# A hybrid decoder layer on one core: the input projection streamed in four passes instead of two, and expert slots of two choices for 64 tokens

## The chip, the cores and the metric

One of the eight cores of a Trainium2 chip runs the whole program. The metric is the device time of one execution, in microseconds; three runs of the kernel before gave 3634.85, 3635.07 and 3640.01 us, median 3635.07 us. The trace of one execution is read below.

## The reference

One layer of inference for 1024 prompt tokens and 32 sample tokens (8 sequences of 4, each with 2048 past positions in a paged cache), all in 32-bit floats. Cut to what is computed:

```python
qa, ka, va, qi, ki, wi, qr, kr, vr, gr = split_cols(rms_norm(h) @ w_in)      # 1024 x 3400
# rotary on qa, ka, qi, ki (first 16 of 64 dims) and on qr, kr (all 128)
sc  = sum_h wi[h] * relu(qi[h] @ ki.T);  sel = top_k(sc, 256)                  # token indexer
att = softmax(qa @ ka[sel].T) @ va[sel]                                        # 8 heads of 64, 2 of k/v
ret = group_norm(retention(qr, kr, vr)) * silu(gr)                             # 4 heads of 128, chunks of 128
h   = h + concat(att, ret) @ w_out
x   = rms_norm(h) ;  q = x @ w_q                                               # 8 heads x 2 halves of 64
v1, i1 = top_k(q1 @ keys1.T, 16);  v2, i2 = top_k(q2 @ keys2.T, 16)
sv, e  = top_k(v1[:, None] + v2[None, :], 16)                                  # of 128 * 128 experts
y   = sum_j softmax(sv)[j] * gelu(u[e[j]] . x) * v[e[j]]                       # 8 * 16 = 128 choices a token
out = rms_norm(h + y)
```

Keys, values, indexer keys and retention states are outputs too.

## The kernel before

**Tiles.** The tokens are nine tiles: 0 to 7 are 128 prompt tokens each, tile 8 (`SAMPLE`) is the 32 sample tokens. Each tile goes through a projection, a *front* (indexer scores, retention, top-k, attention, up to the transposed mix), a *back* (w_out, norm, expert queries, key match, choice of experts) and its *units* (the expert stage).

**Projection.** w_in is cut into 14 column pieces of 256 (one of 72), streamed as 1 MB loads through three buffers `wch`. It is streamed twice: once for tiles 0 and 1, once for tiles 2 to 8 (`FIRST`, `project_steps`). A piece of a tile is eight accumulating matmuls (L917, each two on the chip, since operands are 32 bits), a copy by ScalarE (ACT, L1726), the rotary on VectorE (DVE, L1321 to L1326) and a store to `h_scratch` in DRAM; tile 0's stays in `Hb`. A tile's front begins with the load of its row block back from `h_scratch`.

**Expert stage.** For each of a tile's 128 choices, one *slot*: GpSimd (POOL, L1924) gathers by an indirect DMA one row of 8 KB (u and v of one expert) for each of the 128 tokens, 1 MB, into one of eight places of `ring`; DVE multiplies the u half with the token's normed x and sums it (L1577); ACT makes gelu, coefficient and a diagonal matrix `diag` of the coefficients (L1834, L1837, L1844); TensorE (PE, L1099) multiplies diag with the v half, and adds into `yacc`, the accumulator of 128 tokens by 1024, in PSUM. A *unit* is two slots. Tile 8 packs four choices of 32 tokens into one slot and has 32 slots; there are 1056 slots in all. A place of the ring is free when PE has used it (`row_used`).

**One memory for two phases.** The ring lies where the projection has its streamed pieces, transposed x, rotary tables and staging buffers (`weights` from column 16384 on). So POOL's first gather waits until all tiles are projected and stored (L1929 to L1933), besides the choice of tile 0's experts (`chosen`).

**Order.** `make_schedule` is a planner in Python. It walks through the steps with assumed costs, keeps a clock for PE and DVE and picks at each turn, of the steps that can start first, the one with the earliest due time. Fronts, backs and units have due times 400 us a tile apart (`PERIOD`); the projection of tiles 2 to 8 fills PE where nothing else is ready. The list that comes out is the order of every engine's and every queue's instructions; at run time each engine goes through its part in that order and waits on semaphores. SyncE (SP) issues all plain DMAs in that order as well. PSUM has four short banks given out in turn, two long ones and the two of `yacc`.

**Norm weights.** For each tile the 1024 weights of the FFN norm, and later those of the final norm, are loaded over all 128 partitions into `nw` (512 KB), and multiplied by DVE (L1493, L1585).

Of the kernel before, what the change touches and what calls it, by code (L numbers as in the profile page):

```python
# [24 lines left out]
P = 128  # L25
# [12 lines left out]
FIRST = 2  # L38
HCS = 5
HA, HD, KVH = 8, 64, 2  # L40
# [17 lines left out]
BLK = 16  # L58
SL = PAST + NS
# [3 lines left out]
def constants():  # L63
# [26 lines left out]
    main = np.zeros((P, 280), f)  # L90
# [6 lines left out]
    main[:, 278] = np.arange(P) >= HD  # L97
    dec = np.concatenate([md.reshape(P, -1), qd.reshape(P, -1)], 1)
# [21 lines left out]
def claims(what, t, part):  # L120
# [40 lines left out]
    elif what == "sprobs":  # L161
        names.append(("spT",) + part)
    elif what == "mixT":
        names += [("mixT", t, g) for g in range(2)]
    elif what == "nT":
        names += [("nT", t, g) for g in range(2)]
    elif what == "keys":
        names.append(("keys", t, part))
    return names

def freed_later(name):
# [14 lines left out]
    if kind == "smask":  # L187
        return ("smasked", TILES, name[1:])
    return None
# [101 lines left out]
def back_steps(t):  # L291
# [3 lines left out]
    for j in range(CHUNKS):  # L295
        steps.append(Step("out", t, j, "P", 1.8, 1 if j in (0, 4) else 0, 0.4))
        if j % 4 == 3:
            steps.append(Step("add", t, j // 4, "D", 0.8, 1, 4.0 if j == 3 else 0.3))
    steps += [Step("norm", t, 0, "D", 5.5, 0, 0.3), Step("nT", t, 0, "P", 2.6, 1, 1.8)]
# [10 lines left out]
def project_steps():  # L310

    steps, late = [], None
    for n in range(PIECES):
        for t in range(FIRST, TILES + 1):
            steps.append(Step("piece", t, n, "P", 3.5 if n != 5 else 1.7, 0, 0.7))
# [42 lines left out]
PERIOD, LEAD, LAST, ROW, LATENCY, NEAR = 400.0, 150.0, 1.3, 2.62, 3.4, 0.4  # L358

def make_schedule():
# [7 lines left out]
    s = [("rows", 0, 0), ("rows", 1, 0)]  # L369
    for n in range(PIECES):  # L370
# [7 lines left out]
        if n + 2 <= TILES:  # L378
            s.append(("rows", n + 2, 0))
# [6 lines left out]
    project, projected = Stream(project_steps(), 1e5, PERIOD), []  # L386
    project.due = [1e5 if e.on == "P" else -1e6 for e in project.steps]
    rows_at = 0.0
    chosen, keyed, mixed, seeded, finished, kept = {}, {}, {}, {}, {}, {}
    weighed, summed = {}, {}  # L390
# [20 lines left out]

    def candidates():
        for kind, stream in heads():
# [3 lines left out]
            names = (claimed + claims(*e.entry))[max(len(claimed) - 4, 0):]  # L417
            if any(freed_later(name) not in listed and freed_later(name) for name in names[:-4]):
# [5 lines left out]
            if what == "load" and t:  # L424
# [19 lines left out]
        if t in kept and (t + 1 in seeded or t == TILES):  # L444
            yield "D", kept[t], -1e8, "finish"
# [1608 lines left out]
```

## Time and profile before

| | |
|---|---|
| median of three runs | 3635.07 us (3634.85 to 3640.01) |
| profiled execution, first to last instruction | 3638.6 us; no other time of that execution is given, the span stands for it |
| first gather | 568.2 us after the start |
| busy, of the span | PE 87%, DVE 72%, ACT 35%, POOL 34% |
| DMA | 1256 MB, mean 345 GB/s |
| granted TensorE clock, mean | 0.954 of 2.4 GHz |

PE is TensorE's matmuls and PEld its weight loads; busy time of PE is the union of overlapping matmuls, so it says less of how full the array is than a start-to-start time. A DMA share of 1 means that all 16 engines of the core had packets all the time; sums of packet times can give 1.01.

### The profile page before, as it was taken

The page shows a single profiled execution, that of the slowest core. Times are in us where ns is not written, and L with a number is a line of the kernel's source. Part 1 is how long each engine was busy: PE and PEld are TensorE (multiplying, and loading weights), DVE is VectorE, ACT ScalarE, POOL GpSimd, SP SyncE. Part 2 cuts the span into 40 slices and gives each one's busy share as a digit, 9 for nine tenths or more (in the row PEclk, how much of TensorE's full clock was granted, in tenths as well). Part 3 has the DMA queues.
Part 4 walks back from the last instruction along what each step waited for, and adds up shares of the span by engine and source line. Part 5 has one row for each costly group of instructions (what it writes and reads, how often), then busy time and mean ns, then how long its engine had stood idle before and what let it go on. Part 6 is the DMA issues. An engine that isn't in the chain of part 4 may idle for free.

```text
span 3638.6 us, 34869 instructions
## 1 busy us (share of the span) xinstructions
PE 3151.5 (87%) x10559; PEld 1700.6 (47%) x10559; DVE 2630.1 (72%) x6430; ACT 1264.1 (35%) x3630; POOL 1250.0 (34%) x1084
## 2 busy tenths in 40 slices
PE   8999996887898789888987899789877869897976
PEld 7878784442354335434543454345433424343421
DVE  5237455869668888889888978998856998443655
ACT  3222112542444326432642264227232323332322
POOL 0000002444344434443454344344332333342442
PEclk9999998999999999999999999999989989998999
DMA  5432326999999999999999999999998788999998
GB/s 197 178 104 73 103 69 282 380 422 421 415 417 421 418 387 419 421 413 392 421 414 383 386 385 421 364 377 405 377 391 312 278 312 327 418 381 364 399 422 342
DMA packets 200523, 1256.38 MB, mean 345 GB/s; under 512 B 25488, under 2 KB 41008, under 8 KB 58608
## 3 DMA queue, kind: packets, MB, share of 16 engines
q0 software_dynamic: 155520, 1128.34, 76.2%
q1 hardware_dynamic: 44816, 125.82, 9.5%
q8 instruction: 85, 1.39, 0.2%
q14 instruction: 102, 0.84, 0.1%
HBM read 1232.69 MB, written 20.72 MB: 344 GB/s over the span
## 4 chain that ended last, share of the span: by engine, by line
PE 46%; DVE 26%; DMA 21%; ACT 4%; issue 2%; POOL 1%; SPq 0%; ACTq 0%; POOLq 0%; DVEq 0%
PE yacc L1099 22%; DMA weights<-in_uv,eid 20%; PE bank L917 11%; DVE weights L1577 10%; DVE kv L1440 5%; DVE tiny L1439 5%; PE bank L1062 3%; PE bank L1036 1%; PE bank L988 1%; PE bank L1012 1%; DVE weights L1284 1%; POOL weights L1924 1%; ACT diag L1844 1%; PE bank L1003 1%; PE bank L1078 1%
## 5 line engine op out<-in xcount | busy, mean ns | idle before, releaser
L1099 PE MATMUL yacc<-weights,diag 128*128 128x512 f32 (+1 forms) x4224 | 1999.6, 622 | 350.1 <-ACT diag L1844 349.2
L1924 POOL DMA_INDIRECT weights<-in_uv,eid x1056 | 1222.1, 1157 | 2242.3 <-PE yacc L1099 1603.1
L1577 DVE CUSTOM_DVE_ANT_0 weights<-weights,xn 128x1024 f32<-128x1024 f32 x1056 | 1272.5, 1224 | 678.5 <-DMA weights<-in_uv,eid 666.1
L1099 PEld LDWEIGHTS yacc<-weights,diag 128*128 128x128 f32 (+1 forms) x4224 | 797.4, 195 | 1437.4 <-issue 895.8
L1834 ACT ACTIVATE gl<-hv 128x2 f32<-128x2 f32 x528 | 107.3, 203 | 1619.4 <-DVE hv L1577 1618.4
L917 PE MATMUL bank<-weights 128*128 128x256 f32 (+2 forms) x1792 | 389.5, 377 | 0.0
L1844 ACT ACTIVATE diag<-main,coef 128x128 f32<-128x128 f32 x1024 | 356.3, 394 | 31.7 <-PE yacc L1099 15.2
L917 PEld LDWEIGHTS bank<-weights 128*128 128x128 f32 (+1 forms) x1792 | 316.1, 184 | 64.2 <-issue 8.6
L1837 ACT ACTIVATE coef<-gl,gate 128x1 f32<-128x1 f32 x1056 | 253.3, 287 | 17.3
L1439 DVE MAX8 tiny<-kv 128x8 f32<-128x384 f32 (+6 forms) x224 | 244.9, 1093 | 2.5
L1440 DVE MATCH_REPLACE8 kv<-tiny,kv 128x384 f32<-128x384 f32 (+6 forms) x224 | 241.6, 1079 | 0.0
L1726 ACT ACTIVATE weights<-bank,rx 128x256 f32<-128x256 f32 (+2 forms) x112 | 51.8, 462 | 340.8 <-PE bank L917 340.8
L1062 PEld LDWEIGHTS bank<-weights 128*128 128x128 f32 x1152 | 137.0, 197 | 16.8 <-issue 12.2
L1036 PE MATMUL bank<-weights 128*128 128x512 f32 (+1 forms) x288 | 134.6, 606 | 7.8 <-DVE h L1485 7.8
L1062 PE MATMUL bank<-weights 128*128 128x128 f32 (+1 forms) x1152 | 138.3, 281 | 3.2 <-ACT weights L1796 3.2
L1510 DVE FIND_INDEX8 weights<-weights 128x8 uint32<-128x128 f32 (+1 forms) x396 | 109.1, 288 | 0.0
L1321 DVE TENSOR_TENSOR diag<-weights 128x32 f32<-128x32 f32 (+6 forms) x80 | 18.1, 226 | 124.5 <-ACT weights L1726 123.5
L1506 DVE MAX8 weights<-weights 128x8 f32<-128x128 f32 (+1 forms) x396 | 96.2, 284 | 2.2 <-ACT weights L1820 0.8
L1036 PEld LDWEIGHTS bank<-weights 128*128 128x128 f32 (+1 forms) x288 | 52.6, 185 | 79.5 <-issue 79.2
L1577 DVE DVE_READ_ACCUMULATOR2_ANT hv<- 128x1 f32 x1056 | 86.2, 82 | 0.0
L988 PEld LDWEIGHTS bank<-kv,mid 128*128 128x128 f32 x576 | 73.8, 192 | 25.8 <-issue 23.8
L1834 ACT ACT_TABLE_LOAD x65 | 83.4, 1283 | 1.1
(245 smaller groups left out, 2210.2 us busy)
## 6 DMA issues: line engine op xcount, KB each, us to landing
weights<-in_w_out SPq DMA_DIRECT2D x72, 512.0 KB, 8.5
weights<-in_w_in SPq DMA_DIRECT2D x26, 1024.0 KB, 5.0
weights<-in_uv,eid POOLq DMA_INDIRECT x1056, 11.5
Hb<-h_scratch SPq DMA_DIRECT2D x7, 1700.0 KB, 10.6
h_scratch<-weights SPq DMA_DIRECT2D x91, 128.0 KB, 1.7
nw<-in_wffn SPq DMA_DIRECT2D x9, 512.0 KB, 8.1
nw<-in_wfin SPq DMA_DIRECT2D x9, 512.0 KB, 14.5
weights<-in_x_p SPq DMA_DIRECT2D x8, 512.0 KB, 3.7
```

The costliest lines, as they stand in the source:

```text
L917: mm = nc.tensor.matmul(b[0:R, 0:w], xT[t][:, k, 0:R], wch[j % 3][:, k * w:(k + 1) * w], start=(k == 0), stop=(k == KC - 1))
L988: mm = nc.tensor.matmul(o[:, g * HD:(g + 1) * HD], mid[:, m % 2, k * P:(k + 1) * P], vall[:, kt, HD * (g % 2):HD * (g % 2) + HD], start=(k ...
L1036: mm = nc.tensor.matmul(b[0:R, :], mixT[:, k, 0:R], wout_sb[i % 4][:, 512 * (k - k2):512 * (k - k2 + 1)], start=(k == 0), stop=(k == KC - 1))
L1062: mm = nc.tensor.matmul(b[:, (h % 4) * R:(h % 4 + 1) * R], wq_sb[:, k, h * P:(h + 1) * P], nT[:, k, 0:R], start=(k == 0), stop=(k == KC - 1))
L1099: mm = nc.tensor.matmul(yacc[0:W, 512 * j:512 * (j + 1)], diag[:, n % 4, 0:W], ring[:, n % RING, D + 512 * j:D + 512 * (j + 1)], start=Fal ...
L1439: link(V.max(tiny[0:R, 40:48], a))
L1440: link(V.match_replace(a, tiny[0:R, 40:48], a, CHOSEN))
L1577: ins = V.tensor_tensor_reduce(u, u, xn[:, t % 2, :], 1.0, 0.0, ALU.mult, ALU.add, hv[:, n % RING:n % RING + 1])
L1834: A.activation(gl[:, c:c + PAIR], hv[:, c:c + PAIR], ACT.Gelu).then_inc(gelu_ready, 1)
L1837: ins = A.activation(coef[:, c + s:c + s + 1], gl[:, c + s:c + s + 1], ACT.Copy, scale=gates[:, PAIR * k + s:PAIR * k + s + 1])
L1844: A.activation(diag[:, n % 4, 0:W], select[:, 0:W], ACT.Copy, scale=coef[:, n % RING:n % RING + 1]).then_inc(diag_ready, 1)
L1924: pool.indirect_dma_start(dst, None, table, bass.IndirectOffsetOnAxis(ap=ids, axis=0)).then_inc(s, 16)
```

## The change

1. w_in is streamed four times (`PASSES`): for tiles 0 and 1, as before; for 2 and 3 through the same buffers, as filler beside the chains of tiles 0 and 1; for 4 and 5 as steps at the head of tile 4's front; for 6 to 8 at the head of tile 6's front. The last two passes happen while gathers run: they use memory outside the ring (`Hb`, `spare`, `mid`, and a new `ahead`), and w_in comes in halves of 512 KB through six buffers. POOL's first gather waits for tiles 0 to 3 only.
2. A slot is two choices for 64 tokens: tokens 0 to 63 of a tile (even slots) or 64 to 127 (odd slots), each with two choices on the 128 partitions. `diag` is 128 x 64, and the product goes to 64 partitions of yacc, the lower or the upper half; the two slots of a unit are issued with the two halves next to each other. The normed x stands twice (`xp`), the other half of the partitions filled by a copying DMA (`pack`). The keys are matched in the same layout.
3. The norm weights come from columns in SBUF: PE spreads them over the partitions into two short banks (`wrow`, `frow`), and DVE reads them there. The loads of `nw` are gone; y is scaled in place and stored from `ykeep`.
4. Due times of the fronts are a list (`FRONT_DUE`), tile 0's back is due before tile 1's front, and sums are planned at 1.0 us a slot instead of 1.75.
```diff
+PASSES = [(0, 1), (2, 3), (4, 5), (6, 7, 8)]
+EARLY = 2
+WBUF = 6
...
+HALF = P // 2
...
-def project_steps():
+def project_steps(p):
+    tiles = PASSES[p]
+    steps = [Step("fetch", tiles[0], p, "", 0, 1, 9.0)] if p >= EARLY else []
+    for t in tiles[len(tiles) * (p < EARLY):]:
+        steps.append(Step("rows", t, 0, "P", 2.6, len(steps), 1.8))
+        steps.append(Step("scale", t, 0, "D", 5.0, len(steps), 0.3))
...
-PERIOD, LEAD, LAST, ROW, LATENCY, NEAR = 400.0, 150.0, 1.3, 2.62, 3.4, 0.4
+PERIOD, ROW, LATENCY, NEAR = 400.0, 2.62, 3.4, 0.4
+FRONT_DUE = [(-1200.0, -800.0), (-400.0, 0.0), (-150.0, 400.0), (400.0, 750.0), (700.0, 1200.0), (1200.0, 1550.0),
+             (1500.0, 2000.0), (2000.0, 2350.0), (2350.0, 2870.0)]
...
-    fronts = [Stream(front_steps(t), (t - 2) * PERIOD - LEAD, PERIOD if t < TILES else LAST * PERIOD) for t in range(TILES + 1)]
-    backs = [Stream(back_steps(t), (t - 1) * PERIOD, 0.9 * PERIOD) for t in range(TILES + 1)]
+        ahead = project_steps(PASS[t]) if PASS[t] >= EARLY and t == PASSES[PASS[t]][0] else []
+        fronts.append(Stream(ahead + front_steps(t), begins, ends - begins))
+    backs = [Stream(back_steps(t), (t - 1) * PERIOD if t else -2 * PERIOD, 0.9 * PERIOD) for t in range(TILES + 1)]
...
+    def column(t, s):
+        return HALF * (s % 2) + s // 2 if t < TILES else s
...
+            def load_half(p, h):
+                c0, w = COLS[h // 2]
+                dst, done, _ = half_buffer(p, h)
+                c = KC * c0 + h % 2 * 4 * w
+                sp.dma_start(dst[:, 0:4 * w], w_in[:, c:c + 4 * w]).then_inc(done, 16)
...
+                if what == "fetch":
+                    copied(sp, ("mixT", t - 1, 1))
+                    for u in PASSES[part]:
+                        load_x(u)
...
+                    if t == PASSES[PASS[t]][-1] and part + 3 < PIECES:
+                        filled(sp, ("proj", t, part))
+                        load_half(PASS[t], 2 * part + WBUF)
+                        load_half(PASS[t], 2 * part + WBUF + 1)
...
+                elif what == "pack":
+                    copied(sp, ("wffn", t, 1))
+                    if t < TILES:
+                        for g in range(2):
+                            here, there = slice(HALF * g, HALF * (g + 1)), slice(HALF * (1 - g), HALF * (2 - g))
+                            sp.dma_start(xp[there, t % 2, g, :], xp[here, t % 2, g, :]).then_inc(packed, 16)
...
+            def weight_rows(t, what, c0):
+                for j in range(2):
+                    b = claim((what, t, j))
+                    for k in range(4):
+                        col = colw[:, c0 + 4 * j + k:c0 + 4 * j + k + 1]
+                        mm = nc.tensor.matmul(b[:, k * P:(k + 1) * P], col.broadcast_to((P, P)), ident, start=True, stop=True)
+                    fill(mm, (what, t, j))
...
             def sums(t, k):
-                W = P if t < TILES else NS
-                for s in range(PAIR * k, PAIR * k + PAIR):
-                    n = SLOTS * t + s
-                    pe.wait_ge(diag_ready, n + 1)
-                    for j in range(2):
-                        mm = nc.tensor.matmul(yacc[0:W, 512 * j:512 * (j + 1)], diag[:, n % 4, 0:W],
+                W = HALF if t < TILES else NS
+                n0 = SLOTS * t + PAIR * k
+                pe.wait_ge(diag_ready, n0 + PAIR)
+                for j in range(2):
+                    for n in range(n0, n0 + PAIR):
+                        p0 = HALF * (n % 2) if t < TILES else 0
+                        mm = nc.tensor.matmul(yacc[p0:p0 + W, 512 * j:512 * (j + 1)], diag[:, n % 4, 0:W],
                                               ring[:, n % RING, D + 512 * j:D + 512 * (j + 1)],
                                               start=False, stop=False, skip_group_check=True)
...
                     if t == 0:
-                        pool.wait_ge(rotated, len(turned_at))
-                        copied(pool, ("proj", TILES, PIECES - 1))
+                        pool.wait_ge(rotated, ROTATED * EARLY_TILES[-1])
+                        copied(pool, ("proj", EARLY_TILES[-1], PIECES - 1))
...
-    nc = _bacc.Bacc("TRN2", target_bir_lowering=False, num_devices=1)
+    nc = _bacc.Bacc("TRN2", target_bir_lowering=False, num_devices=1, dynamic_dma_scratch_size=4096)
```

## Rows read from the trace of the kernel before

**Rows 1.** The page's 40 slices of the span, busy tenths of each.

```profile
PE   8999996887898789888987899789877869897976
DVE  5237455869668888889888978998856998443655
DMA  5432326999999999999999999999998788999998
```

**Rows 2.** Stretches before and after the first gather: length, busy us, PEclk, DMA, GB/s.

```profile
core 0: us, PE busy (x) PEld busy (x) DVE busy (x) ACT busy (x) POOL busy (x), PEclk, DMA share, GB/s
0.00:568.20 568.20, 540.06 (x2694) 445.23 (x2694) 270.81 (x1325) 122.54 (x330) 0.22 (x5) 0.98 0.34 117
568.20:3638.60 3070.40, 2611.48 (x7865) 1255.41 (x7865) 2359.34 (x5105) 1141.55 (x3300) 1249.75 (x1080) 0.95 0.95 387
```

**Rows 3.** The chain of waits, just before the first gather: start, us, what.

```profile
446.27 118.81 PE bank L917 x544
```

**Rows 4.** The timeline: DVE's last step of tile 0's choice of experts.

```profile
382.61 0.29 DVE L1567 TENSOR_TENSOR gate<-gate,tiny 128x128 f32<-128x128 f32 x1
```

**Rows 5.** Waits of POOL's gathers: total us, times, longest.

```profile
POOL weights L1924 <- PE yacc L1099: 1603.1, 864, 23.6
POOL weights L1924 <- issue: 639.2, 192, 567.7
```

**Rows 6.** Shorter stretches of the gathers' phase (columns of rows 2).

```profile
620.00:640.00 20.00, 1.18 (x2) 0.67 (x3) 19.10 (x47) 1.38 (x5) 0.00 (x0) 0.56 0.39 163
911.30:1251.80 340.50, 300.44 (x902) 147.48 (x901) 240.10 (x592) 140.71 (x403) 150.97 (x129) 0.98 1.01 418
1596.10:1951.00 354.90, 315.38 (x966) 161.60 (x965) 310.43 (x709) 146.78 (x411) 153.89 (x129) 0.96 0.99 406
1951.00:2316.30 365.30, 320.75 (x990) 162.39 (x989) 320.61 (x707) 150.02 (x411) 153.79 (x129) 0.96 0.96 390
2698.20:3163.80 465.60, 378.33 (x1144) 173.31 (x1145) 363.76 (x622) 141.39 (x413) 154.83 (x142) 0.90 0.84 328
2900.00:3000.00 100.00, 69.45 (x152) 28.09 (x151) 99.04 (x171) 28.65 (x88) 28.67 (x27) 0.87 0.75 293
3500.00:3600.00 100.00, 74.85 (x161) 22.60 (x160) 53.04 (x97) 25.70 (x98) 41.06 (x40) 0.98 1.01 421
```

**Rows 7.** Groups by line: busy us, mean ns, idle before.

```profile
L917 PE MATMUL bank<-weights 128*128 128x256 f32 (+2 forms) x1792 | 389.5, 377 | 0.0
L1321 DVE TENSOR_TENSOR diag<-weights 128x32 f32<-128x32 f32 (+6 forms) x80 | 18.1, 226 | 124.5 <-ACT weights L1726 123.5
```

**Rows 8.** Line 917 alone, from tile 0's front to its choice: PE, PEld, clock, DMA.

```profile
131.00:383.00 252.00, 183.96 (x854) 147.43 (x852) 0.97 0.27 91
```

**Rows 9.** DMA issues: count, KB each, us to landing.

```profile
weights<-in_w_out SPq DMA_DIRECT2D x72, 512.0 KB, 8.5
weights<-in_w_in SPq DMA_DIRECT2D x26, 1024.0 KB, 5.0
h_scratch<-weights SPq DMA_DIRECT2D x91, 128.0 KB, 1.7
nw<-in_wffn SPq DMA_DIRECT2D x9, 512.0 KB, 8.1
```

**Rows 10.** DMA queues: packets, MB, share of 16 engines over the span.

```profile
q0 software_dynamic: 155520, 1128.34, 76.2%
q1 hardware_dynamic: 44816, 125.82, 9.5%
```

**Rows 11.** The timeline of PE: one sample step in four strips, and a unit behind it.

```profile
2691.14 1.06 PE L1184 MATMUL bank<-mid,spare 128*32 128x512 f32 x8 [1.18 <-ACT mid L1872]
2692.14 3.70 PE L1099 MATMUL yacc<-weights,diag 128*128 128x512 f32 x8
```

More of the change, by code:

```diff
@@ L165, in claims @@
     elif what == "nT":
-        names += [("nT", t, g) for g in range(2)]
+        names += [("nT", t, h) for h in range(2 if t < TILES else 1)]
     elif what == "keys":
         names.append(("keys", t, part))
+    elif what == "wrow":
+        names += [("wffn", t, j) for j in range(2)]
+    elif what == "frow":
+        names += [("wfin", t, j) for j in range(2)]
     return names
@@ L188, in freed_later @@
         return ("smasked", TILES, name[1:])
+    if kind == "wffn":
+        return ("norm", name[1], 0)
+    if kind == "wfin":
+        return ("finish", name[1], 0)
     return None
@@ L307, in back_steps @@
     return steps
-def project_steps():
-    steps, late = [], None
+def project_steps(p):
[4 more added lines that the diff above has]
+        steps.append(Step("scale", t, 0, "D", 5.0, len(steps), 0.3))
+    late = None
     for n in range(PIECES):
-        for t in range(FIRST, TILES + 1):
-            steps.append(Step("piece", t, n, "P", 3.5 if n != 5 else 1.7, 0, 0.7))
+        for t in tiles:
+            steps.append(Step("piece", t, n, "P", 3.5 if n != 5 else 1.7, 0 if late else 1, 0.7))
             if late:
@@ L410, in heads, with blocked @@
             yield "project", project
+    def blocked(entry):
+        names = (claimed + claims(*entry))[max(len(claimed) - 4, 0):]
+        return any(freed_later(name) not in listed and freed_later(name) for name in names[:-4])
     def candidates():
@@ L416, in candidates @@
             ready = stream.ready()
-            names = (claimed + claims(*e.entry))[max(len(claimed) - 4, 0):]
-            if any(freed_later(name) not in listed and freed_later(name) for name in names[:-4]):
+            if blocked(e.entry):
                 continue
@@ L423, in candidates @@
                 ready = max(ready, keyed[t - 1])
-            if what == "load" and t:
+            if what in ("load", "fetch") and t:
                 if t > 1 and not projected:
@@ L479, in make_schedule @@
                 back += 1
+        elif kind == "frow":
+            t = len(rowed)
+            s.append(("frow", t, 0))
+            claimed += claims("frow", t, 0)
+            clock["P"] = start + 2.0
+            rowed[t] = clock["P"] + 0.3
         elif kind == "unit":
@@ L1807, in turn_norm @@
                 if t >= 2:
-                    act.wait_ge(y_scaled, t - 1)
-                keep(t, "nT", nT, 0)
-                keep(t, "nT", nT, 1)
+                    act.wait_ge(y_out, 16 * (t - 1))
+                n = min(rows(t), HALF)
+                for h in range(rows(t) // n):
+                    b = filled(act, ("nT", t, h))
+                    src = b[:, 0:KC * n].rearrange("p (k n) -> p k n", k=KC)
+                    release(A.activation(nT[:, :, n * h:n * (h + 1)], src, ACT.Copy), ("nT", t, h))
             def peer_queries(t, i):
@@ L1938, in unit @@
                         pool.wait_ge(row_used, n - RING + 1)
-                    gather(ring[:, n % RING, :], uv, eid[:, t % 2, s:s + 1], row_in[n % RING])
+                    c = column(t, s)
+                    gather(ring[:, n % RING, :], uv, eid[:, t % 2, c:c + 1], row_in[n % RING])
             def ik_page(b):
```

287 lines of the change are left out of this document (169 added, 118 removed).

## The prediction

> **What bounds the kernel now.** I read the 40 slices first, then the stretches, the waits, the chain, and last the groups by line. The reader is to see two phases in the slices [rows 1]: up to about 568 us the DMA engines are mostly idle, and after it they stand at 9 nearly to the end. The split at the first gather [rows 2] puts numbers on it: before it PE is busy 540 of 568 us with the DMA share at 0.34; after it the DMA share is 0.95 at 387 GB/s over 3070.4 us, PE 85%, DVE 77%. In the first phase PE is the bound: the last things before the first gather are 34 projection pieces in a row, 118.81 us [rows 3]. The gathers of tile 0 had been ready long before: its experts were chosen at 382.9 us [rows 4], and POOL waited for the second pass of w_in to leave the ring's memory [rows 5]. In the second phase POOL waits for rows to be freed by PE, 1603 us in all [rows 5]; that reads like a PE bound, but where the share is 1.01 (tile 1, and 3500 to 3600 us, at 418 and 421 GB/s [rows 6]) the DMA engines have nothing left to give, and a faster PE only moves POOL's wait. So the second phase is 0.95 x 3070.4 = 2917 us of DMA work, 2888 us at the full share of 1.01, plus 182 us lost (the two digits of the share make that good to 15 us either way). The largest single loss is 2698 to 3164 us: share 0.84 with DVE at 364 of 466 us, and 0.75 in a slice where DVE has 99 of 100 us [rows 6]. That is the sample tile's top-k on DVE, not PE.
>
> **Part 1: the first gather comes earlier.** The projection of eight tiles is 389.5 us of PE [rows 7], 48.7 us a tile. Five tiles (4 to 8) leave the phase before the gathers: 5 x 48.7 = 243 us, and 568 - 243 = 325 us if PE stays the bound there. Their ten transposes' copies, x loads and scales go as well; I cost that at nothing, since they lay beside PE. What is late next is tile 0's own choice of experts, 382.9 us before. Up to then PE did 184 us of pieces, 854 matmuls at 16 a piece or 53 pieces [rows 8], where tiles 2 and 3 need only 28; the 25 that go are some 88 us, in one queue with tile 0's chain, and their rotations leave DVE. In the new due times tile 0's back steps also stand ahead of tile 1's front. So the choice falls between 295 (all 88 us gained) and 383 us (none). I take 335 us for the first gather: a little over PE's own 325, and near the middle of the choice.
>
> **Part 2: what the gathers' phase gets.** Two more passes of w_in: two took 26 x 1024 KB and two small pieces [rows 9], so 27.3 MB. Stores of projected tiles: 91 x 128 KB were seven tiles, so 1.7 MB a tile and 7.2 MB for 4.25 tiles; with keys, values, x and rope 10.6 MB. The packing copies are 8 x 2 x 256 KB = 4.2 MB. Out go 18 loads of the norm weights, 512 KB each [rows 9]: 9.4 MB, replaced by small matmuls. With the first gather at 335 us, tile 1's eight w_out chunks of 512 KB [rows 9], residual and projected rows (6.5 MB) fall into the phase too. Net 27.3 + 10.6 + 4.2 - 9.4 + 6.5 = 39.2 MB. SyncE's queue moved 125.82 MB in 9.5% of the span, 364 GB/s [rows 10]: 108 us. So (2917 + 108)/1.01 = 2995 us is the floor of the phase. The Trainium skill ("DMA: Bandwidth & Descriptors", the section on the anatomy of one SWDGE DMA) gives a fit with 436 GB/s; no stretch here passes 422, and by the page's rate the floor would be some 100 us lower and the total about 3360. The measured 421 decides, and the sum keeps it.
>
> The smaller descriptor scratch (4096 bytes) I cost at nothing: 155520 packets [rows 10] over 1080 gathers are 144 each, nine on each of 16 engines, and eight slots keep 72 in flight. No row bounds it, so the range keeps an end for it.
>
> **Part 3: the halves.** A pair of slots is eight matmuls of 512 columns. On the full array these take 3.70 us [rows 11]. In the sample tile eight matmuls of the same length in four column strips take 1.06 us [rows 11], so matmuls that write different column strips of the array run beside each other. With two strips a pair costs four in a row, about 1.9 us. Over 512 pairs PE loses about 880 us of 2611, and gets 243 for the moved pieces and, as estimates, 100 for tile 1's chain and 30 for weight rows: about 2100 of 2995 us. PE stops being a bound, and hides the pieces. ACT's diag of 64 columns is at most as dear as that of 128. Keys are matched by twice as many matmuls, but two strips side by side; nothing.
>
> **Part 4: DVE.** It had 2359 us in the phase. Added: rotations of five tiles, six rows of 80 instructions like the one in [rows 7], 106 us for eight tiles, so 66; five scales, an estimate of 22; four half STTs in place of one in norm, 12 over eight tiles; tile 1's chain, an estimate of 70. That is 2530, 84% of 2995. Tiles 3 and 4 ran at 87 and 88% with DMA shares of 0.99 and 0.96 [rows 6], so DVE does not bind on average, but its order is fixed ahead: where a run of top-k rounds or a rotation that waits for PE stands ahead of a unit, landed rows wait. SyncE gets 14 x 2 half loads per pass, each behind a wait for a piece; queued behind it are stores, w_out chunks and the packing. These wait on PE's order, and six half buffers are three pieces ahead, so I cost them at nothing; if a load is late PE stands still with eight slots in flight, up to 20 us of DMA work.
>
> The other new waits: PE's sums ask for both diags of a pair at once, with pieces and fronts queued behind them; the two are neighbours on ACT, so nothing. DVE's first unit of a tile waits for the packing and ACT's copy of y for the store of the tile before; both were issued long ahead, nothing. The weight rows hold two of PE's four short banks until norm has read them, and front steps behind them wait: 17 times some 7 us of norm, at most 120 us of PE, which has the room.
>
> Losses: 182 before. Half of what lay outside the sample stretch (104) should go with PE's load, the 78 of the sample stretch stay: 130. Bounds: 0 (tile 1's share held throughout) and 260 (the sample stretch's loss twice, as DVE is fuller).
>
> **Sum.** 335 + 2995 + 130 = 3460 us against the span of 3638.6. The page gives no time around the span; the median of the runs shown is 3.5 us below it, so 3457 on the scale of the median, 4.9% faster.
>
> **Rivals.**
> - The start does not move past tile 0's old choice, and nothing of the losses goes: 383 + 2995 + 182 = 3560, median scale 3557. For it: that choice is a latency chain on DVE and PE. Against it: 53 pieces stood among its steps.
> - DVE decides the last third: the projection of tiles 6 to 8 comes in front of tile 6, so the fronts of 7 and 8 meet the back steps and units as at 2698 us, over two tile periods instead of one: 335 + 2995 + 260 = 3590, 3587 on the median's scale. For it: 99 of 100 us. Against it: the due times of fronts 7 and 8 are 100 to 150 us later, and DVE was half idle after 3164 us.
> - Everything overlaps: choice at 295, losses 50: 3340.
> - The other side: the two column halves do not run beside each other, because they add into the same columns of yacc with their own weights each. Then PE keeps 2611 and adds 243 + 100 + 30, 2984 us, and at the share of a dense tile period, 0.88 (321 of 365 [rows 6]), the phase is 3390 us: 335 + 3390 = 3725. It decides from 3300 us on, that is if PE has over 2900 us of work. For it: one accumulator. Against it: the four strips of [rows 11] share a bank as well.
> - The clock. In 620 to 640 us PE had 1.18 us of work and the granted clock was 0.56, mostly the lower level of 1.2 GHz; in 2900 to 3000 us with PE at 69% it was 0.87 [rows 6]. A PE with 70% of work could fall. It binds only below 2100/2995 = 0.70; at 0.56 throughout the phase would be 3750 and the total 4085. The Trainium skill ("TensorE: Matmul & The Clock Gate", on HAM oscillation) has PE throttled again between bursts that wait for DMA, which is what the pairs become; by the rows the clock comes back as PE fills, so little chance.
>
> **Chances.** Forecast 0.66, late start 0.12, DVE in the last third 0.11, everything overlaps 0.03, halves in series 0.06, clock 0.02. The range 3340 to 3600 takes in the bounds (295 and 383; losses 0 to 260) and leaves out the last two cases and tails of the others. Faster by over 0.2%, about what can be told from no change here (7 us): 0.90. Within it: 0.03. Slower: 0.07.
>
> **What would show it.** The first gather at about 335 us instead of 568; the DMA share over the rest near 0.97; a pair of slots on PE in about 1.9 us; PE's busy share near 70% and POOL's wait still put down to PE, since that is where a full ring shows; DVE at 84%. I am wrong if the pair still takes 3.7 us, if the first gather comes after 400 us, or if the share after it falls under 0.92, with DVE or pieces of w_in in the chain of waits where the gathers stand now.

## The result and the profile after

The change made the kernel slower: 3725.59 us median (3721.88 to 3728.41, 4 runs) beside 3634.97 us for the kernel before in the same job, ratio 1.0239 with a 95% interval of 1.0226 to 1.0252. Forecast were 3457 us. The profiled span is 3726.6 us.

First the slices of the new page, beside those of [rows 1], with the granted clock.

```profile
PE   8985766666889547857899736865776655666757
DVE  4346987898655897799664798699764999434355
PEclk9997877888989759968899968976878876888779
DMA  5636999999999979999999867997998776899698
```

The DMA engines come to 9 in the fifth slice instead of the eighth, as they were to. But the 9s have holes: one slice at 7, then groups like 867 and 776. Most of the holes lie under 9s of DVE, and shortly in front of the first two groups PE has 8 and 9 and DVE 4 to 6. One hole is of another kind, slice 38 (6), where DVE has 3: in 3500 to 3520 us PE is busy for 19.5 of 20 us, at a granted clock of 0.50, with the expert queries of the sample tile (L1166), and there POOL has its longest wait for PE, 31.5 us.

The same in stretches; columns as in [rows 2]: both sides of the first gather, two stretches in which w_in passes run beside gathers (tiles 4 and 5; 6 to 8), one behind each, one late one, and the tile periods that begin at the first gathers of tiles 6 and 7.

```profile
0.00:309.90 309.90, 253.49 (x1314) 217.06 (x1315) 144.50 (x669) 63.48 (x165) 0.20 (x4) 0.93 0.46 160
309.90:3726.60 3416.70, 2395.82 (x9727) 1052.17 (x9725) 2507.15 (x5795) 1136.22 (x3463) 1222.59 (x1080) 0.83 0.91 360
960.00:1201.00 241.00, 212.04 (x924) 127.38 (x923) 128.65 (x324) 63.29 (x230) 87.07 (x74) 0.94 1.01 413
1300.00:1400.00 100.00, 48.09 (x108) 10.62 (x108) 97.59 (x220) 19.39 (x68) 31.98 (x26) 0.57 0.75 274
1816.00:2075.00 259.00, 249.91 (x1188) 148.96 (x1188) 145.03 (x450) 69.32 (x238) 72.25 (x68) 0.99 0.93 366
2200.00:2300.00 100.00, 54.98 (x192) 19.99 (x190) 97.83 (x181) 38.50 (x92) 31.88 (x26) 0.70 0.67 251
2900.00:3000.00 100.00, 60.08 (x216) 18.19 (x214) 99.03 (x157) 28.81 (x92) 32.02 (x28) 0.80 0.75 296
2709.90:3209.10 499.20, 318.06 (x1261) 122.17 (x1261) 391.90 (x714) 132.95 (x413) 157.73 (x144) 0.78 0.80 310
3209.10:3619.50 410.40, 278.59 (x1075) 113.95 (x1075) 186.39 (x385) 111.31 (x376) 144.31 (x137) 0.78 0.88 357
```

The reader is to see an alternation. During the second late pass PE is full (250 of 259 us) and DVE at 56%: a pass stands at the head of a front, so in the order of the list that front's DVE work comes behind it. After the pass DVE is full (98 of 100 us) and PE and the DMA engines wait for it (0.67). No engine is full on average, yet in 95% of the stretches of 20 us in the phase one of PE, DVE and the DMA engines is at 90% or more. That was so before the change too; but then the DMA engines were in 81% of these stretches, now in 69%. The last two rows hold the sample tile's front and last 499 and 410 us; before the change the same two periods took 465.6 [rows 6] and 367 us.

What fills DVE behind the pass (groups of DVE in 2200 to 2300 us: busy us, mean ns, idle before):

```profile
L1690 DVE CUSTOM_DVE_ANT_0 weights<-weights,xp 128x1024 f32<-128x1024 f32 x28 | 33.2, 1222 | 0.5
L1548 DVE MATCH_REPLACE8 kv<-tiny,kv 128x896 f32<-128x896 f32 x17 | 18.3, 1076 | 0.0
L1547 DVE MAX8 tiny<-kv 128x8 f32<-128x896 f32 x16 | 17.5, 1092 | 0.3
```

The products of 28 slots in 100 us, where a full DMA stretch lets 40 gathers start [rows 6, the last], and between them the top-k rounds of tile 6, delayed by the pass.

More views answer to [rows 4], [rows 5] and [rows 11]: the last step of tile 0's choice, the waits of POOL's gathers, PE's timeline with one unit and one piece of a late pass, a unit where the clock is low, and the page's group of all of them.

```profile
308.72 0.29 DVE L1680 TENSOR_TENSOR gate<-gate,tiny 128x128 f32<-128x128 f32 x1
```

```profile
POOL weights L2044 <- PE yacc L1206: 1774.1, 442, 31.5
POOL weights L2044 <- DVE gate L1680: 309.5, 1, 309.5
```

```profile
1054.34 1.94 PE L1206 MATMUL yacc<-weights,diag 128*64 128x512 f32 x8
1056.21 3.72 PE L1005 MATMUL bank<-ahead,spare 128*128 128x256 f32 x16
1305.17 3.68 PE L1206 MATMUL yacc<-weights,diag 128*64 128x512 f32 x8 [4.66 <-ACT diag L1962]
```

```profile
L1206 PE MATMUL yacc<-weights,diag 128*64 128x512 f32 (+1 forms) x4224 | 1346.0, 759 | 817.4 <-ACT diag L1962 817.1
```

The first gather now waits for the choice and comes at 309.9 us. A pair of slots takes 1.94 us at a granted clock of 1.00 (1050 to 1060 us); at 0.50, the lower level (1305 to 1309 us), it takes 3.68 us, as much as a unit before. Over the phase the units are 1346 us of PE, 2.55 us each. Both steps did what the change says.

### The profile page after: what moved, and what is told of

Its sections match the earlier page's. It is cut to its first block, busy times and chain, and to the rows that moved or that the text cites. A ratio compares the mean times of both kernels' runs of the same rounds, so it can differ in the third digit from the quotient of the medians.

```text
span 3726.6 us, 36052 instructions
## 1 busy us (share of the span) xinstructions
PE 2649.3 (71%) x11039; PEld 1269.2 (34%) x11039; DVE 2651.6 (71%) x6464; ACT 1199.7 (32%) x3627; POOL 1222.8 (33%) x1084
## 4 chain that ended last, share of the span: by engine, by line
DVE 36%; DMA 26%; PE 25%; ACT 5%; issue 5%; POOL 3%; SPq 0%; DVEq 0%; ACTq 0%; POOLq 0%
DMA weights<-in_uv,eid 21%; DVE weights L1690 12%; PE bank L1005 9%; PE yacc L1206 8%; DVE kv L1548 6%; DVE tiny L1547 6%; POOL weights L2044 3%; PE bank L1166 2%; DVE weights L1623 2%; PE bank L1124 2%; DMA weights<-in_w_out 2%; DVE weights L1392 2%; DVE weights L1619 1%; DMA h_scratch<-spare 1%; DMA Hb<-in_w_in 1%
## 5 line engine op out<-in xcount | busy, mean ns | idle before, releaser
L1206 PE MATMUL yacc<-weights,diag 128*64 128x512 f32 (+1 forms) x4224 | 1346.0, 759 | 817.4 <-ACT diag L1962 817.1
L1690 DVE CUSTOM_DVE_ANT_0 weights<-weights,xp 128x1024 f32<-128x1024 f32 x1056 | 1270.9, 1224 | 735.7 <-DMA weights<-in_uv,eid 724.9
L1206 PEld LDWEIGHTS yacc<-weights,diag 128*64 128x64 f32 (+1 forms) x4224 | 314.7, 162 | 1666.4 <-ACT diag L1962 1137.0
L1962 ACT ACTIVATE diag<-main,coef 128x64 f32<-128x64 f32 x1024 | 300.4, 340 | 34.6 <-PE yacc L1206 18.6
L1005 PE MATMUL bank<-weights 128*128 128x256 f32 (+1 forms) x896 | 196.2, 379 | 1.1 <-DVE xp L1605 1.0
L1005 PEld LDWEIGHTS bank<-weights 128*128 128x128 f32 x896 | 167.6, 195 | 24.0 <-issue 1.7
L1166 PE MATMUL bank<-weights 128*128 128x128 f32 (+1 forms) x1152 | 149.9, 292 | 6.5 <-ACT weights L1928 3.7
L1166 PEld LDWEIGHTS bank<-weights 128*128 128x128 f32 x1152 | 145.5, 209 | 24.5 <-issue 20.0
L1005 PE MATMUL bank<-Hb,spare 128*128 128x256 f32 (+3 forms) x520 | 112.9, 367 | 0.0
L1005 PEld LDWEIGHTS bank<-Hb,spare 128*128 128x128 f32 (+1 forms) x520 | 85.4, 177 | 29.9 <-issue 12.0
L1005 PE MATMUL bank<-ahead,spare 128*128 128x256 f32 (+1 forms) x400 | 93.0, 387 | 2.9 <-DVE xp L1605 2.9
L1076 PE MATMUL bank<-kv,mid 128*128 128x64 f32 x576 | 82.3, 291 | 16.3 <-ACT mid L1899 16.1
```

Source lines behind the costliest of these rows:

```text
L1005: mm = nc.tensor.matmul(b[0:R, 0:w], xT[t][:, k, 0:R], rhs[k], start=(k == 0), stop=(k == KC - 1))
L1076: mm = nc.tensor.matmul(o[:, g * HD:(g + 1) * HD], mid[:, m % 2, k * P:(k + 1) * P], vall[:, kt, HD * (g % 2):HD * (g % 2) + HD], start=(k ...
L1166: mm = nc.tensor.matmul(b[:, (h % 4) * R:(h % 4 + 1) * R], wq_sb[:, k, h * P:(h + 1) * P], nT[:, k, 0:R], start=(k == 0), stop=(k == KC - 1))
L1206: mm = nc.tensor.matmul(yacc[p0:p0 + W, 512 * j:512 * (j + 1)], diag[:, n % 4, 0:W], ring[:, n % RING, D + 512 * j:D + 512 * (j + 1)], sta ...
L1690: ins = V.tensor_tensor_reduce(u, u, xp[:, t % 2, s % 2 if t < TILES else 0, :], 1.0, 0.0, ALU.mult, ALU.add, hv[:, n % RING:n % RING + 1])
L1962: A.activation(diag[:, n % 4, 0:W], select[:, 0:W], ACT.Copy, scale=coef[:, n % RING:n % RING + 1]).then_inc(diag_ready, 1)
```

## The experiments

Theories: **T1**, late passes and units alternate, each filling one engine while the others wait. **T2**, the halves cost it. **T3**, the lower TensorE clock. **T4**, the bytes of the two more passes. **T5** came up after the first four runs: the order of the list, that is the due times. All medians of these runs are of 4 executions (`due_earlier`: 10) beside the kernel before in the same job (3641 to 3646 us); percentages are the ratio to it.

**Two or three passes instead of four.** The list of passes is changed, with the memory of before for transposed x, and due times to match: in `halves_only` those of the last fronts are as before the change, so it differs in the order too.

```diff
-PASSES = [(0, 1), (2, 3), (4, 5), (6, 7, 8)]
+PASSES = [(0, 1), (2, 3, 4, 5, 6, 7, 8)]      # halves_only
+PASSES = [(0, 1), (2, 3, 4, 5), (6, 7, 8)]    # one_late_three
+PASSES = [(0, 1), (2, 3, 4, 5, 6), (7, 8)]    # one_late_two
...
```

> The changed kernel with w_in streamed twice, as before the change (tiles 0 and 1, then 2 to 8 before the first gather), and everything else of the change kept: slots of two choices of 64 tokens, the norm weights as PE rows, the pack copies. T1 (the late passes bind one after another with the units): no late pass, so no alternation; the gather phase is as long as before the change (3067 us) or up to 60 us shorter, the first gather near 570 us: 3580 to 3640 us. T2 (the halves themselves cost the time): the loss of 91 us stays, 3700 us or more. T3 (the lower clock of a TensorE that is busy less): PE is as little busy as in the changed kernel, the clock falls below 0.90 and the time is above 3680 us.

> The changed kernel with three passes: tiles 0, 1; 2 to 5 before the first gather; 6 to 8 in the front stream. First gather near 430 us. T1: the stretch of the pass of tiles 4 and 5 (periods of 428 and 406 us against 344 and 355 before) is gone, some 120 us, for a start later by 120 us; the other pass stays: 3640 to 3720 us. T4 (the added traffic of w_in is the cost): 14 MB less at 0.42 MB per us, 33 us less than the changed kernel's traffic, but a later start by 120 us: about 3810 us.

> The changed kernel with three passes: tiles 0, 1; 2 to 6 before the first gather; 7 and 8 (the 32 sample tokens) in the front stream. First gather near 490 us. T1: one short late pass; between the kernel without a late pass and the one whose late pass has three tiles: 3600 to 3680 us.

Measured: 3676.36 us (+0.9%, interval 0.7 to 1.1), 3740.38 us (+2.7%) and 3731.03 us (+2.5%). All three are above T1's ranges; `halves_only` is below T2's 3700 and T3's 3680 us as well. The two stretches of the kernel with halves and two streams (columns of rows 2), and its longest wait of PE before the first gather:

```profile
0.00:624.90 624.90, 546.55 (x2774) 446.00 (x2774) 282.36 (x1331) 122.36 (x330) 0.21 (x5) 0.95 0.31 107
624.90:3669.50 3044.60, 2086.75 (x8265) 807.14 (x8265) 2371.66 (x5133) 1078.11 (x3295) 1219.97 (x1080) 0.83 0.96 389
```

```profile
PE bank L1100 <- DVE tiny L1577: 40.8, 1, 40.8
```

PE loses 525 us of work in the gather phase against [rows 2], and the phase only 26 us. The 57 us at the start include 41 in which PE stood, a matter of order (tile 0's back was due 400 us earlier than before the change). The halves, with the norm rows, packing copies and rotary of the change, neither cost nor bring much here. The other two had first gathers at 469 and 518 us, but the sample tile's front due as late as in the change or later (from 2350 and 2400 us; before the change 2250), and the same long periods of tiles 6 and 7 (499 and 410, 499 and 419 us): three late tiles, two or five, it made next to no difference to them.

**No late passes.** Nothing of tiles 4 to 8 is projected; their fronts read rows of tiles 1 to 3, so they choose other experts too.

```diff
-        ahead = project_steps(PASS[t]) if PASS[t] >= EARLY and t == PASSES[PASS[t]][0] else []
+        ahead = []
...
+                        u = t if t < 4 else 1 + t % 3
+                        sp.dma_start(Hb[0:R, :], h_dram[u * P:u * P + R, :]).then_inc(h_in, 16)
...
```

> The changed kernel without its two late passes at all: tiles 4 to 8 are not projected (left out: 35 of 63 projected tile-pieces' work after the first gather, with their x, w_in, rope and h_scratch traffic); their fronts load the rows of tiles 1 to 3 instead and see zero keys for tiles 4 to 7. T1: the late passes are what the gather phase of 3417 us has too much; it falls to 3000 to 3070 us, the time to 3310 to 3390 us, a gain of 340 us, several times what their PE time beside idle engines or their bytes would give. T4: only the bytes go (28 MB of w_in and 17 MB of x, h_scratch: 110 us at most), 3615 us. T2: nothing of it was the passes: 3650 to 3725 us.

Measured 3470.87 us (-4.8%), 255 us below the change's median, but 80 above T1's range: the phase is 3164 us, longer than that of two streams by 119 us without a single late pass. Its last two full periods show where (columns of rows 2):

```profile
2454.50:2957.00 502.50, 317.16 (x1261) 122.53 (x1261) 392.24 (x714) 132.26 (x408) 156.68 (x144) 0.77 0.80 307
2957.00:3369.00 412.00, 271.54 (x1075) 112.27 (x1075) 187.35 (x388) 113.14 (x383) 148.86 (x137) 0.79 0.89 358
```

These two are as long as in the changed kernel, 502 and 412 us. The passes do not make them; the due times of the last fronts, 100 to 150 us later than before the change, might. That is T5.

**Earlier due times.** One list is shifted by 150 us, with and without late passes; in `half_topk` and `little_w` one cost of the changed kernel is cut, its order kept.

```diff
-FRONT_DUE = [(-1200.0, -800.0), (-400.0, 0.0), (-150.0, 400.0), (400.0, 750.0), (700.0, 1200.0), (1200.0, 1550.0),
-             (1500.0, 2000.0), (2000.0, 2350.0), (2350.0, 2870.0)]
+FRONT_DUE = [(-1200.0, -800.0), (-400.0, 0.0), (-300.0, 250.0), (250.0, 600.0), (550.0, 1050.0), (1050.0, 1400.0),
+             (1350.0, 1850.0), (1850.0, 2200.0), (2200.0, 2720.0)]      # due_earlier, no_late_earlier
...
+                if t < TILES and part % 2:                               # half_topk
+                    return
...
+                R = P if h < WBUF else 1                                 # little_w
+                sp.dma_start(dst[0:R, 0:4 * w], w_in[0:R, c:c + 4 * w]).then_inc(done, 16)
```

> The changed kernel with one list edited: the due times of the front streams of tiles 2 to 8 lie 150 us earlier, so that the order written out for the engines places late passes and fronts earlier among the units; nothing is computed otherwise. T5 (late dues of the last fronts cost the periods of tiles 6 and 7, 499 and 410 us, against 454 and 359 us in the kernel with two streams of w_in and its fronts due 100 to 150 us earlier): 90 to 120 us are won, 3600 to 3640 us, and these two periods fall to about 450 and 360 us. T1 (late passes and units alternate whatever the order): the gain stays below 40 us, 3685 to 3725 us.

> The kernel without late passes (tiles 4 to 8 are not projected and load rows of tiles 1 to 3) with the same earlier due times. T5: its gather phase of 3164 us falls to that of the kernel with two streams, 3044 us, and the time to 3350 to 3370 us; the difference to the changed kernel with the same due times is then what the late passes cost by themselves: 108 us of DMA time by the prediction's sum, and 150 us more if T1 holds beside T5. T1 alone: 3440 to 3475 us, no change from the due times.

> The changed kernel with every second round of the attention's top-k of prompt tiles 2 to 7 left out (128 instead of 256 keys are marked): 170 us of VectorE time less, by the groups of MAX8 and MATCH_REPLACE8; the order of everything else as it is. T1 (VectorE at 98% behind each late pass is what binds there): 100 us or more of the 170 are won, 3560 to 3625 us. T5 (order and dues): the fronts still stand at the same places of the order, 3640 to 3700 us. If DMA alone binds: 3700 us or more.

> The changed kernel with 44 of the 56 half loads of w_in in the late passes cut to one partition of 128 (stale weights take part in the products: the projections of tiles 4 to 8 are wrong): 22 MB less, 53 us at 420 MB per us. T4 (bytes): 50 us are won, about 3675 us. T1: less than 30 us, 3695 to 3725 us, since the passes' DMA time returns as idle DMA time behind them.

Measured: `due_earlier` 3643.00 us (0.0%, interval -0.1 to +0.1), `no_late_earlier` 3441.31 (-5.5%), `half_topk` 3605.40 (-0.9%), `little_w` 3697.19 (+1.5%). From one list alone 2.4% are won, the whole loss. The periods of tiles 6 and 7 of the kernel with earlier dues, then those of tiles 0 and 1:

```profile
2724.90:3177.50 452.60, 303.01 (x1148) 112.76 (x1149) 365.50 (x640) 140.11 (x428) 157.13 (x139) 0.79 0.84 332
3177.50:3529.40 351.90, 230.57 (x862) 81.90 (x860) 180.22 (x366) 84.56 (x324) 141.57 (x131) 0.76 0.97 396
309.70:696.20 386.50, 242.97 (x1004) 103.39 (x1002) 300.68 (x755) 147.81 (x426) 143.06 (x129) 0.81 0.91 371
696.20:1078.20 382.00, 295.78 (x1283) 153.50 (x1284) 280.76 (x762) 137.07 (x425) 140.78 (x128) 0.90 1.01 411
```

Those of tiles 6 and 7 are as T5 said, 453 and 352 us, 105 us less. Those of tiles 0 and 1 are 30 us longer each than with the change's own list (355 and 352 us): a shift helps at one end and costs at the other. Without late passes the shift won only 30 us of the 100 expected; T5's size is not the same everywhere. The 170 us of DVE were worth 121 (3.3% of the time), so DVE's work is on the path, as T1 has it; whether as a full engine or as a part of the front's chain this run does not tell. The 22 MB were worth some 30 us, at T1's bound (its range began at 3695 us) and short of T4's 50: the bytes are the smaller part.

**Searched due times.** The planner's clock at the end of its list (its own assumed costs) was taken as a judge, and the due times of tiles 2 to 8 searched with it.

```diff
+FRONT_DUE = [(-1200.0, -800.0), (-400.0, 0.0), (-125.0, 350.0), (425.0, 550.0),
+             (550.0, 975.0), (1125.0, 1400.0), (1300.0, 1850.0), (1825.0, 2350.0), (2450.0, 2970.0)]   # dues_searched
...
-PERIOD, ROW, LATENCY, NEAR = 400.0, 2.62, 3.4, 0.4
+PERIOD, ROW, LATENCY, NEAR = 400.0, 2.85, 3.4, 0.4                                                      # dues_slow_rows
...
+FRONT_DUE = [(-950.0, -550.0), (-550.0, -150.0), (400.0, 1150.0), (175.0, 725.0), (675.0, 1075.0), (1075.0, 1475.0), (1475.0, 1875.0), (1875.0, 2250.0), (2175.0, 2995.0)]   # before_searched
```

The lists of `dues_slow_rows` and `halves_searched` are left out here.

> The changed kernel with the due times of the fronts of tiles 2 to 8 replaced by a list found by search, with the planner that writes the order as the judge: its own clock ends at 3336 us with this list, at 3542 with the change's, at 3460 with all dues 150 us earlier (measured spans 3726.6 and 3638.0, 185 and 178 us above the plan). T5 (the order, not a resource, sets the loss): the span follows the plan, 3336 + 180 = 3516, so 3490 to 3560 us. T1 (late passes and units alternate on DMA, PE and VectorE whatever the order): it stays at the 3643 us of the earlier dues, 3600 us or more.

> The same with the planner's time for a gathered row raised from 2.62 to 2.85 us, nearer to the 2.9 us of DMA time that a gather has for itself and its share of the other loads (3109 us over 1056), and a list of dues searched with that: its plan ends at 3404 us. If the planner's too fast rows are part of the 180 us by which spans exceed plans, the excess falls to about 110 us: 3490 to 3540 us, at or below the other list. If not: 3404 + 180, 3585 us.

> The kernel before the change with its due times searched in the same way; the plan ends at 3534 us against 3572 (measured 66 us above). T5: some 20 to 40 us are won, 3595 to 3630 us, so that what the other lists win is not tuning alone. If the units of 3.70 us on TensorE hold the gather phase: no change, 3635 to 3650 us.

> The kernel with halves and two streams of w_in, no late pass, with searched dues and the back stream of tile 0 due as before the change (in the first such kernel it was due 400 us earlier, and TensorE stood for 41 us before the first gather, which began at 625 instead of 568 us). The plan ends at 3413 us against 3501. T5: 3413 + 100 to 170 us, 3515 to 3585 us; the change's early start is then worth the difference to the late passes with a searched list. If the halves bring nothing in the gather phase (3044 against 3070 us): 3610 to 3640 us.

Measured: 3584.09 us (-1.7%, interval -1.9 to -1.5), 3580.86 (-1.7%), 3610.96 (-0.9%) and 3609.01 (-0.9%). The order is worth 4.1% to the changed kernel, 0.9% to the one before: T5 holds, though the span did not follow the plan all the way (24 us above the range), and the slower rows changed nothing (3404 + 180, the second case). With the order searched in the same way, everything but the late passes (halves, norm rows, packing, rotary) brings nothing (3609 against 3611), and the whole change 27 us. The gather phases of `dues_searched`, `before_searched` and `halves_searched` (columns of rows 2), and, second, what is left behind the second late pass of the first:

```profile
310.00:3580.70 3270.70, 2344.16 (x9727) 1043.55 (x9727) 2506.52 (x5795) 1142.17 (x3467) 1217.68 (x1080) 0.84 0.94 376
2000.00:2100.00 100.00, 46.22 (x115) 10.93 (x112) 97.87 (x164) 21.45 (x68) 25.21 (x22) 0.73 0.63 231
```

```profile
569.70:3610.10 3040.40, 2611.82 (x7865) 1257.58 (x7865) 2355.69 (x5105) 1138.83 (x3298) 1236.40 (x1080) 0.95 0.96 391
```

```profile
584.90:3601.30 3016.40, 2074.34 (x8265) 815.36 (x8265) 2368.29 (x5133) 1079.71 (x3297) 1204.09 (x1080) 0.83 0.97 393
```

The last two speak against T3: clocks of 0.95 and 0.83 in the phase, the same time. They do not isolate it, since the kernel at 0.83 also has less to do on PE. Where PE was full in the changed kernel's second late pass the clock was 0.99; of the DMA time lost in the changed kernel's phase, 29 of 338 us lie in stretches of 20 us with PE at 90% or more and the clock under 0.7. T3 is a small part at most by these numbers; no run holds the clock apart.

**What the passes, DVE, the halves and the planner's prices are worth with that order.** The first two are the kernels of above with the searched list; the third undoes the halves in the sums; the fourth raises the planner's prices to durations of the trace and searches again.

```diff
-        diag = sb("diag", [P, 4, HALF])                                  # full_width
+        diag = sb("diag", [P, 2, 3 * HALF])
...
-                        mm = nc.tensor.matmul(yacc[p0:p0 + W, 512 * j:512 * (j + 1)], diag[:, n % 4, 0:W],
+                        mm = nc.tensor.matmul(yacc[0:W, 512 * j:512 * (j + 1)], diag[:, n // 2 % 2, d0:d0 + W],
...
-PERIOD, ROW, LATENCY, NEAR = 400.0, 2.62, 3.4, 0.4                       # dues_measured
+PERIOD, ROW, LATENCY, NEAR = 400.0, 2.75, 3.4, 0.4
+FRONT_DUE = [(-1200.0, -800.0), (-400.0, 0.0), (0.0, 300.0), (425.0, 550.0), (550.0, 1025.0), (1125.0, 1400.0), (1300.0, 1800.0), (1800.0, 2350.0), (2475.0, 2970.0)]
```

> The kernel without late passes (tiles 4 to 8 not projected, their fronts load rows of tiles 1 to 3) with the searched due times of the kernel of 3584 us. If with this order the late passes cost only their DMA time (3109 us busy in the changed kernel's gather phase, 2974 without the passes: 135 us): 3435 to 3460 us. If they still leave idle DMA time behind them as in the changed kernel (307 us against 190): 250 us less than 3584, 3330 to 3350 us.

> The kernel of 3584 us (searched due times) with every second top-k round of tiles 2 to 7 left out, 170 us of VectorE. With the change's own due times the same cut won 120 us. If VectorE at 97 to 99% still binds for a time behind each pass: 80 us or more are won, 3505 us or less. If the better order took those stretches away: 40 us or less, 3545 us or more.

> The kernel of 3584 us (searched due times) with the sums over the whole array as before the change: the diagonal of each slot in 128 columns, the other half zeros, the pair's eight products one after another; list and loads unchanged. The pair goes back from 1.94 to about 3.70 us and TensorE from 2344 to about 3050 us in the gather phase of 3271. If the halves carry the late passes (TensorE is at 80 to 98% in them already): 3640 to 3760 us, with the clock back above 0.93. If they bring nothing here either: 3570 to 3610 us.

> The changed kernel with the planner's prices raised to what the trace shows under load (a row 2.75 us, a late pass's piece 4.2, its first loads 20, a front's load 12, the sample tile's steps 10 to 15% longer) and due times searched with them; its plan ends at 3438 us. If wrong prices make the rest of the shortfall: 3438 + 110, 3535 to 3565 us. If not: within 15 us of the kernel of 3584 us.

Measured: 3401.17 us (-6.5%), 3519.44 (-3.4%), 3719.23 (+2.1%) and 3567.60 (-2.0%, interval -2.2 to -1.9). The late passes cost 183 us, between the two cases of the expectation; DVE's 170 us are worth 65, between them too. `full_width` speaks against T2: with sums over the whole array the same list takes 135 us more. That list was planned for sums at 1.0 us a slot, so a list of its own might take some of the 135 us back; none was tried. Its sums and its phase, and its second late pass, where PE has no idle time left:

```profile
L1206 PE MATMUL yacc<-weights,diag 128*128 128x512 f32 (+1 forms) x4224 | 2020.1, 627 | 350.1 <-ACT diag L1963 349.8
```

```profile
310.00:3719.00 3409.00, 2948.22 (x9727) 1521.18 (x9725) 2506.97 (x5795) 1146.10 (x3467) 1211.48 (x1080) 0.95 0.91 361
1729.90:1977.90 248.00, 248.00 (x933) 151.75 (x931) 149.73 (x454) 64.10 (x221) 68.49 (x59) 1.00 0.88 330
```

So the halves paid only where PE has the late passes to do as well. `dues_measured`, 16 us below `dues_searched` and so at the edge of both its cases, is the fastest that computes everything; its phase:

```profile
310.00:3558.30 3248.30, 2339.22 (x9725) 1036.08 (x9725) 2504.35 (x5798) 1136.92 (x3465) 1216.33 (x1080) 0.85 0.94 379
```

## Why the prediction was wrong

The table applies the prediction's own sum to the traces: first gather, then length of the rest; its floor is share x length / 1.01, and what remains is lost. The share's two digits make floor and loss good to 17 us, a difference of two to some 20.

| kernel | first gather | phase | floor | lost |
|---|---|---|---|---|
| forecast | 335 | 3125 | 2995 | 130 |
| before | 568 | 3070 | 2888 | 182 |
| after | 310 | 3417 | 3078 | 338 |
| halves, two streams | 625 | 3045 | 2894 | 151 |
| no late passes | 310 | 3164 | 2945 | 219 |
| no late passes, searched list | 310 | 3084 | 2931 | 153 |
| searched list | 310 | 3271 | 3044 | 227 |
| prices and list (`dues_measured`) | 310 | 3248 | 3023 | 225 |
| before, searched list | 570 | 3040 | 2890 | 150 |
| halves, searched list | 585 | 3016 | 2897 | 120 |

**Part 1** was right, its 335 us some 25 too late: the choice moved to 309 us, with all but 14 of the 88 us gained.

**Part 2** was too small: the floor rose by 190 instead of 107 us. The late passes' share of that is 133 (3078 - 2945). The other 57 have no bytes to them: without late passes the phase moves 376 x 3164 = 1190 MB, as before (387 x 3070 = 1188). Why the same bytes take more packet time no run tells. The smaller descriptor scratch and the packing copies, which the prediction left open or costed by bytes, are in the kernel with two streams too, and its floor is 2894. The prediction's 422 GB/s holds for slices and stretches of 100 us; in the kernel before one of 20 us (660 to 680) had 425. The Trainium skill ("DMA: Bandwidth & Descriptors", anatomy of one SWDGE DMA), with its 436 GB/s, would have put the floor lower still; the trace does not agree: no slice of the changed kernel's page passes 422 GB/s.

**Part 3**: the price of a pair was right at the full clock (1.94 us, forecast about 1.9), the sum and the use were not. The units lost 654 us of PE (1999.6 to 1346.0), not 880, since many pairs ran at the lower clock; so PE had 2396 us instead of 2100, and the busy share of 70% came out as forecast because the phase was longer too. "Half of what lay outside the sample stretch should go with PE's load": 525 us less PE (`halves_only`) gave 31 us less loss.

**Part 4, the losses, is the step that failed.** "DVE does not bind on average" is true (2507 of 3417 us, 73%) and was the wrong question. The sentence behind it, that DVE's order is fixed ahead, was the right one, and got no price. 130 us were taken, 338 measured. Cut into stretches of 20 us, 231 of the 338 lie where DVE is at 90% or more, 50 where PE alone is; before the change it was 101 and 24 of 161 (added up from finer shares, so the total can differ from the table's by some 20). The page's chain that ended last says the same, before and after:

```profile
PE 46%; DVE 26%; DMA 21%; ACT 4%; issue 2%; POOL 1%; SPq 0%; ACTq 0%; POOLq 0%; DVEq 0%
DVE 36%; DMA 26%; PE 25%; ACT 5%; issue 5%; POOL 3%; SPq 0%; DVEq 0%; ACTq 0%; POOLq 0%
```

It is the prediction's own sign of being wrong: a share under 0.92 (0.91), with DVE in the chain. By the runs, 158 us of the miss are the order: that is what due times and prices win back (3726 to 3568), through loss and floor together. The late passes themselves leave idle DMA time: 119 us with the change's own list (338 - 219), 74 with the searched one (227 - 153). That is T1, in a smaller part than was thought. The idle time that the late passes leave and the order of the list had both been put at nothing in the sum.

**The rivals.** "DVE decides the last third", at 3587 us, named the right engine and a part of the place: of the added loss some 55 us lie from tile 6's gathers on, some 120 before them, around the two late passes. The prediction held the later due times against it, but they were the cause, not the cure: with the late list the two periods of the sample tile's front take 499 and 410 us, with the earlier one 453 and 352. "Halves in series" gives 3725 us, which the kernel happened to take; that is luck, since its mechanism is refuted by the 1.94 us. Its sum (PE 2984, phase 3390) was meant for the sums at full width, and `full_width` indeed has PE 2948 and 3409. The clock fell to 0.57 in 1300 to 1400 us, mostly the lower level of 1.2 GHz, with PE busy in 48 of 100 us and DVE in 98; it cost PE time, but what it cost the whole no run isolates. The Trainium skill ("TensorE: Matmul & The Clock Gate", HAM oscillation) has the clock fall between bursts that wait for DMA. The trace agrees that it falls between bursts; but here they wait for their diagonals (51.9 of these 100 us), behind a full DVE.

**Still open**: what would win back the 225 us still lost with the best list. In stretches of 20 us, 136 of 214 lie where DVE is at 90% or more, so the larger part falls together with a full engine; the rest may be the chains of the fronts, which no run tells apart. What the lower clock costs and what `full_width` would take with a list of its own are open too.

## What to carry to other kernels

A share below one on every engine is no room by itself: where the order is written out ahead, look at what stands in front of what, and price a serial step at the head of a stream by the work it holds back, not by its own engine time. When a change moves work into a phase whose order a planner writes, its due times belong to the change; give before and after the same care for the order before judging either. Work taken from one engine (525 us of PE) buys little where another holds up most of the lost time: here 31 us, until the late passes used the room.

## What the runs showed of the hardware

Two column halves of the array, with weights of their own and one accumulator of two partition halves, ran beside each other: eight products of 512 columns in 1.94 us against 3.70 [rows 11] and 3.60 in `full_width`. Fewer weight columns alone do not do it: the sample tile's units in the kernel before, with 32 columns and all in one strip, take 0.49 us a product (at a granted clock of 0.90), no less than the 0.46 us of those with 128 columns.

```profile
3559.41 10.20 PE L1099 MATMUL yacc<-weights,diag 128*32 128x512 f32 x21
```

These 1.94 us are at a granted clock of 1.00; at 0.50 the same eight products took 3.68 us. The granted clock of the phase was 0.95 with PE at 86% (`full_width`) and 0.83 at 70% (after). The kernel before and the one with halves, at 0.95 and 0.83 with searched lists, took the same time, with 2612 and 2074 us of PE.
